# Expert down weights loaded by pairs of k tiles with whole rows, in a two-layer hybrid block on one core

### Which function is being tuned?

```python
def grouped_moe(h, w_router, router_bias, w_gate, w_up, w_down):
    ...
    combine = jnp.sum(jax.nn.one_hot(top_idx, N_EXPERTS, dtype=jnp.float32) * top_w[..., None], axis=1)
    hidden = jax.nn.silu(jnp.einsum('nd,edf->nef', tok, w_gate)) * jnp.einsum('nd,edf->nef', tok, w_up)
    hidden = hidden * combine.astype(h.dtype)[..., None]
    return jnp.einsum('nef,efd->nd', hidden, w_down).reshape(b, t, d)
```

### What was edited?

The load of a down chunk takes two of the four k tiles (256 rows of the expert's 512 by 1024 down matrix) with all 1024 columns, in contiguous runs of 4 KB. Before, it took all four k tiles and 512 of the columns, in runs of 2 KB. The down products of a chunk then fill both output banks, six matmuls each, and each bank is complete only in the second chunk. So both evictions wait for the second chunk's last matmul, and the wait for the banks to be free stands ahead of the first chunk's products alone. The number of matmuls, the order of sums in each bank and the sizes of all chunks stay. The transposes of rows and of the hidden values are written in another way and address the same elements.

```diff
                 def down(x_, s, q_):
                     w = moe_w_down[l, bass.ds(x_, 1)] if not isinstance(x_, int) else moe_w_down[l, x_:x_ + 1]
-                    load(q_, w.rearrange("e (k p) n -> p (e k) n", p=P)[:, :, 512 * s:512 * (s + 1)], 4)
+                    load(q_, w.rearrange("e (k p) n -> p (e k) n", p=P)[:, 2 * s:2 * s + 2, :], 2)
...
+                    row = flat(T[:, T_XROW + 2 * i:T_XROW + 2 * i + 2, :]).rearrange("s (k p) -> s k p", k=KT)
                     for hf in range(2):
                         for k in range(4):
-                            last = tp(bank[2 + hf][:, P * k:P * k + P], T[:, T_XROW + 2 * i + hf, P * k:P * k + P])
+                            last = tp(bank[2 + hf][:, P * k:P * k + P], row[:, 4 * hf + k, :])
                         last.then_inc(e["xt"], 1)
...
+                    hid = T[:, T_HID + x0 % 2, :].rearrange("s (k p) -> s k p", k=4)
                     for k in range(4):
-                        last = tp(bank[4 + x0 % 2][:, P * k:P * k + P], T[:, T_HID + x0 % 2, P * k:P * k + P])
+                        last = tp(bank[4 + x0 % 2][:, P * k:P * k + P], hid[:, k, :])
...
                         pe.wait_ge(s_lo, x_ * 6 + (K + c0 + t_ + 1))
-                        if x0:
-                            pe.wait_ge(e["y"], x_ * 2 + (e["n32"] + 2 * x0 + t_ - 1))
-                        w_hi, w_lo = hi_exp(C_, q), lo_view(C_, 4)
-                        for k in range(4):
-                            h_hi, h_lo = T_R[:, T_HT + i, P * k:P * k + P], T_R[:, T_HT_LO + i, P * k:P * k + P]
-                            mm(bank[6 + t_][:, :], h_hi, w_hi[:, k, :], start=(k == 0), stop=False)
-                            mm(bank[6 + t_][:, :], h_hi, w_lo[:, k, :], start=False, stop=False)
-                            last = mm(bank[6 + t_][:, :], h_lo, w_hi[:, k, :], start=False, stop=(k == 3))
+                        w_hi, w_lo = (v_.rearrange("p (k m) n -> p k m n", k=2) for v_ in (hi_exp(C_, q), lo_view(C_, 4)))
+                        for m in range(2):
+                            if x0 and not t_:
+                                pe.wait_ge(e["y"], x_ * 2 + (e["n32"] + 2 * x0 + m - 1))
+                            for k in range(2):
+                                h_hi, h_lo = (T_R[:, t0_ + i, P * (2 * t_ + k):P * (2 * t_ + k) + P] for t0_ in (T_HT, T_HT_LO))
+                                mm(bank[6 + m][:, :], h_hi, w_hi[:, k, m, :], start=(t_ + k == 0), stop=False)
+                                mm(bank[6 + m][:, :], h_hi, w_lo[:, k, m, :], start=False, stop=False)
+                                last = mm(bank[6 + m][:, :], h_lo, w_hi[:, k, m, :], start=False, stop=(t_ + k == 2))
                         last.then_inc(e["used"], 1)
...
                 def y_out(x_, x0, t_):
 
-                    act.wait_ge(e["used"], x_ * 6 + (e["n96"] + min(6 * x0 + 9, 6 * N_EXPERTS - 1) + t_))
+                    act.wait_ge(e["used"], x_ * 6 + (e["n96"] + min(6 * x0 + 10, 6 * N_EXPERTS)))
                     act.wait_ge(e["yst"][x0 % 2], x_ * 8 + (8 * (x0 - x0 % 2) + 16))
```

### Where does the old version spend its time?

One profiled execution on the slowest core, in us unless ns is written; L12 is line 12 of the kernel. 1 busy time (PEld: TensorE's weight loads), 2 busy tenths in 40 slices (PEclk: granted clock), 3 DMA queues, 4 the chain that ended last, 5 costly groups with the idle time before them and its releaser, 6 DMA issues.

```text
span 2266.9 us, 34015 instructions
## 1 busy us (share of the span) xinstructions
PE 2019.1 (89%) x13913; PEld 1596.4 (70%) x13913; DVE 1250.4 (55%) x1783; ACT 1034.4 (46%) x1394; POOL 380.1 (17%) x371
## 2 busy tenths in 40 slices
PE   5999879899988998979999849999998997999995
PEld 3786444457886887667777648786788896777774
DVE  2385102255445334368888654835554665788884
ACT  2334322332134333447777633274224454677772
POOL 3165000002330000011111021910232000011110
PEclk9999979869999999979999969999999998999997
DMA  9436776500001442259999936562000673799994
GB/s 272 120 106 158 222 216 192 186 1 2 2 2 56 95 109 75 75 183 380 386 389 393 328 127 108 98 137 56 2 3 2 144 192 112 281 393 392 393 393 149
DMA packets 248305, 392.82 MB, mean 173 GB/s; under 512 B 8046, under 2 KB 131204, under 8 KB 248048
## 3 DMA queue, kind: packets, MB, share of 16 engines
q1 hardware_dynamic: 232512, 339.76, 47.8%
q0 software_dynamic: 14640, 48.00, 5.9%
q10 hardware_dynamic: 1024, 3.22, 0.4%
HBM read 369.85 MB, written 21.10 MB: 172 GB/s over the span
## 4 chain that ended last, share of the span: by engine, by line
PE 67%; DMA 13%; DVE 9%; ACT 5%; issue 4%; POOL 1%; DVEq 0%; ACTq 0%; SPq 0%; POOLq 0%
PE bank L830 34%; DMA W<-in_moe_w_gate_dram 9%; PE bank L814 3%; PE bank L1361 3%; DVE W_R L2280 3%; PE bank L1362 2%; PE bank L1363 2%; PE bank L1087 2%; PE bank L1066 2%; PE bank L1166 2%; DMA W<-in_w_in_dram 2%; PE bank L1171 2%; PE bank L848 1%; PE bank L856 1%; PE bank L1148 1%
## 5 line engine op out<-in xcount | busy, mean ns | idle before, releaser
L830 PE MATMUL bank<-T_R 128*128 128x512 f32 (+1 forms) x1792 | 529.3, 363 | 55.5 <-POOL T_R L683 21.1
L2280 DVE TENSOR_TENSOR W_R<-W,T_R 128x2048 fp32r<-128x2048 f32 x192 | 431.2, 2287 | 8.3 <-ACT T_R L1792 6.1
L1792 ACT ACTIVATE T_R<-W 128x2048 fp32r<-128x2048 f32 x192 | 367.8, 1919 | 145.4 <-DMA W<-in_moe_w_gate_dram 56.9
L830 PEld LDWEIGHTS bank<-T_R 128*128 128x128 f32 x1792 | 334.9, 196 | 110.4 <-issue 30.9
L830 PE MATMUL bank<-T_R,W_R 128*128 128x512 f32 (+1 forms) x1088 | 387.1, 356 | 0.0
L1361 PE MATMUL bank<-T_R 128*128 128x512 f32 x512 | 209.1, 408 | 28.2 <-DVE W_R L2280 28.2
L830 PEld LDWEIGHTS bank<-T_R,W_R 128*128 128x128 f32 x1088 | 213.1, 196 | 27.7 <-issue 1.2
L1362 PE MATMUL bank<-W_R,T_R 128*128 128x512 f32 x512 | 202.4, 395 | 0.0
L1363 PE MATMUL bank<-T_R 128*128 128x512 f32 x512 | 202.4, 395 | 0.0
L814 PE MATMUL bank<-C,T 128*128 128x128 f32 (+2 forms) x731 | 120.9, 305 | 79.4 <-DVE T L2483 31.8
L814 PEld LDWEIGHTS bank<-C,T 128*128 128x128 f32 (+2 forms) x731 | 93.2, 155 | 131.7 <-DVE T L2483 32.7
(11 more groups left out here) (268 smaller groups left out, 3245.7 us busy)
## 6 DMA issues: line engine op xcount, KB each, us to landing
W<-in_w_in_dram SPq DMA_DIRECT2D x64, 1024.0 KB, 11.2
W<-in_moe_w_gate_dram SPq DMA_DIRECT2D x64, 1024.0 KB, 8.8
W<-in_moe_w_up_dram SPq DMA_DIRECT2D x64, 1024.0 KB, 8.4
W<-in_moe_w_down_dram SPq DMA_DIRECT2D x64, 1024.0 KB, 7.6
W<-in_w_ada_dram SPq DMA_DIRECT2D x48, 1024.0 KB, 9.4
y_rows<-T POOLq DMA_DIRECT2D x32, 512.0 KB, 6.5
W<-in_w_out_dram SPq DMA_DIRECT2D x8, 1024.0 KB, 6.2
W<-in_w_branch_na_dram SPq DMA_DIRECT2D x4, 1024.0 KB, 5.0
```

What stands on the lines that cost most here:

```text
L830: last = mm(bank[b][:, TOK - w_:TOK], a_, r_, start=(k == 0), stop=(k == n - 1))
L1792: sc.activation(flat(hi_exp(C_, q_x)), flat(w_view(C_, 4)), ACT.Copy).then_inc(s_hi, 1)
L2280: ve.tensor_tensor(flat(lo_view(C_, 4)), flat(w_view(C_, 4)), flat(hi_exp(C_, q_x)), ALU.subtract).then_inc(s_lo, 1)
```

### How long did it take before?

| | before |
|---|---|
| median of 3 runs | 2270.48 us (2269.93 to 2271.73) |
| the profiled execution's own time | 2268.65 us |
| its span in the profile | 2266.9 us |
| PE busy | 2019.1 us (89%) |
| DVE busy | 1250.4 us (55%) |
| ACT busy | 1034.4 us (46%) |
| DMA moved | 392.82 MB, 248305 packets, mean 173 GB/s |
| chain that ended last | PE 67%, DMA 13%, DVE 9%, ACT 5%, issue 4% |

### What did the forecast say?

The prediction took DMA to limit both expert stages, with TensorE close behind. From 2270.5 us it took off 11 us for merged packets and added 1.2 us for last evictions: 2261 us, range 2252 to 2271 us.

### What happened to the run time?

Change in run time: +0.71%.

| | before | after |
|---|---|---|
| median | 2271.11 us (2269.93 to 2273.74, 4 runs) | 2288.16 us (2284.26 to 2289.76, 4 runs) |
| the profiled execution's own time | 2268.65 us | 2288.5 us |
| its span in the profile | 2266.9 us | 2286.8 us |

The changed kernel is slower: the ratio is 1.0071, with a 95% interval of 1.0054 to 1.0088. The forecast was 2261 us, in the other direction.

A forecast was written before the change was run, and what follows sets the result against it.

The forecast's parts named there:

- DMA is the limit, TensorE close behind: Both expert stages: the two queues' packets took 90.6% and 13.8% of DMA engine time; TensorE waited 12.0 us in 11 waits.
- the bound: First gate chunk's low part: DMA time saved is kernel time saved up to TensorE's wait, about 1.1 us per expert.
- The first eviction and the split behind it move back by about 1 us: ScalarE: first eviction goes back about 1.3 us, next up chunk's split about 1 us, hidden behind VectorE's gate chunks.
- A merged pair of packets saves 14 ns: Down-weight loads: 512 merged pairs per expert save 0.45 us, about 0.4 us since shares add up to 104%.
- the term of 11 us: Saving from merged down-weight packets over 28 experts in the saturated stretches: 11 us.
- Behind each layer's last expert an eviction of 0.60 us is added: End of each layer's expert stage: one eviction no longer hidden, +1.2 us in all.
- The case named for the other side: 4 KB packets save nothing on reads and later evictions delay splits 0.3 us per expert: 2279 us; chance of slower 0.08.

### Why was the prediction wrong?

The main cause of the outcome: both evictions of an expert's output now wait for the last down product, and GpSimd issues the store behind them and the gather of token rows for a later expert behind the store. In the kernel before, a gather was issued at 1198.68 us and its rows were transposed from 1207.81 on. With the median of 8.8 us from issue to landing it landed at about 1207.5, an estimated slack of 0.3 us; between 1040 and 1270 us TensorE's weight loads already waited for the rows 6 times in 12 experts, 3.4 us in all. In the changed kernel the store is issued 3.7 us behind the start of the last down product (1199.78 to 1203.47), where it was 2.3 us (1195.48 to 1197.80), and the slack is gone. Eviction, store, gather, transposes and down products then form a loop of 19.3 us, against a period of 18.6 us before. Over the two stages TensorE waited 37.6 us for rows, where it was 6.3 us. Three runs show it. The old kernel with nothing changed but the later evictions took 1.0061 times as long (1.0036 to 1.0086), beside 1.0071 for the whole change. The changed kernel with the gather issued one expert earlier, ahead of the store, took 1.0006 (0.9985 to 1.0027). The same early gather in the old kernel took 0.9991 (0.9972 to 1.0010), so it gives back only what the change had taken. How the loss is shared between the layers is less clear: the later evictions alone lengthened layer 1 by 1.0 us and layer 2 by 8.9 in the profile, the whole change by 4.4 and 9.6.

Point by point:

- "DMA is the limit, TensorE close behind, and DMA time saved is kernel time saved up to TensorE's 1.1 us of wait per expert." This was right of the chain through the gate load, and incomplete. The 12.0 us in 11 waits are those of TensorE's weight loads; its matmuls stood still for 8.0 us in 12 waits, 0.7 us per expert, so the bound was put too wide. And a second chain, through the gather, was almost as long; its slack of some 0.3 us per expert can be read from the trace of the kernel before.
- "The first eviction and the split behind it move back by about 1 us, which stays hidden, since VectorE is busy with two gate chunks." This is the step that failed. It priced one follower of ScalarE, VectorE's splits, and left out the other, GpSimd's store and the gather behind it in the same instruction stream. For VectorE it was nearly right: it waited 1.2 us per expert for splits (14.7 us in 12 experts), with TensorE's wait for its result down to 1.4 us in all. But in the old kernel with the late evictions and the early gather 0.26% stays (0.10 to 0.41%). The later splits are a candidate for it (VectorE waited 5.3 us for splits between 1040 and 1270 us, where it was 1.9), but that is not shown: in the changed kernel with the early gather VectorE waited 4.6 us, and no loss was left to see.
- "A merged pair of packets saves 14 ns, 0.45 us per expert, 11 us in all." The price of 165 ns for a 4 KB packet came from the stores and gathers of the other queue. In the changed kernel's weight queue, 30,555 packets of 2 and 4 KB took 0.887 x 16 x 230 = 3264 us. By their 75.16 MB 6,144 are of 4 KB, and at 88.7 ns for each of the 24,411 others (3334 us over 37,604 in the kernel before) a 4 KB packet took 179 ns, as long as two of 2 KB (177 ns). In the changed kernel with the early gather the same sum gives 165 ns, so the figure depends on what the queues are doing, and the term of 11 us rests on a price that no run confirms. The timed difference between 4 KB and 2 KB runs, both with late evictions and early gather, was 0.20%, 4 to 5 us, with intervals that overlap, so a saving is not shown. The Trainium skill, in "DMA: Bandwidth & Descriptors", section "Why small descriptors are slow (HBM only)", gives a fixed overhead of about 3 cycles per packet beside one cycle for 32 bytes. That is an estimate of 131 cycles for 4 KB against 134 for two of 2 KB, 2.2%; these traces, at 165 and 179 ns, neither confirm it nor exclude it.
- "Behind each layer's last expert an eviction of 0.60 us is added, 1.2 us in all." This was too small to be told apart: from the 14th store to the gather of results, layer 1 took 31.5 us before and 30.1 after, layer 2 took 28.0 and 26.8.
- The case named for the other side had the right direction (2279 us, by later splits and no saving on packets) and the wrong carrier: what carried the loss was the gather.

What is not settled: in the changed kernel, putting both evictions ahead of the split took away TensorE's waits for rows (5.1 us in 3) and did not help the time (1.0068); with the early gather added it was 1.0031. The delay of the split and the place of the gather's transfers may both cost there, and the runs do not part them. Open too is what holds the rest of 0.26% in the old kernel with late evictions and early gather.

### What carries over to other kernels?

When an eviction or another producer moves later, list all that follow it, the DMA issues first, and then what stands behind each of them in the same engine's stream: here an independent gather stood behind a store, and 1.4 us of delay, with a slack of some 0.3 us, turned a period of 18.6 us into a loop of 19.3 us. For each DMA compare issue plus landing time with the start of its reader in the trace of the kernel before; with a slack of 0.3 us that DMA is all but a second critical path. A load layout that makes two outputs complete together, where one was complete half-way, gives up an overlap, and that price has to be set beside what the layout saves.

### What did the runs show of the hardware?

- In these stages a gather of 0.5 MB took 8.8 us to land at the median in the kernel before and 8.3 us in the changed one, 4.3 us at best, although its bytes at 390 GB/s are only 1.3 us. It shares the engines with the weight loads. The Trainium skill, in "DMA: Bandwidth & Descriptors", section "Queues, rings and completion order", says that each DMA engine takes its queues in turn, a packet at a time. The long landing beside a full weight queue agrees with that; no run here measured the gather on an idle queue.
- Merging 2 KB packets into 4 KB ones took 16,384 packets away. In the changed kernel a merged packet took 179 ns where the pair took 177, by the sum above; with the early gather added it was 165 ns. In the changed kernel the down loads landed sooner after their issue, 5.9 us at the median where it was 7.6, while the kernel became slower.
- A short pause can cost twice: in the old kernel with only the evictions later, the wait of TensorE for rows in layer 2 (until 1983.09 us) was followed by 3 us at a granted clock of 0.50 (1.2 GHz), with down products 0.43 us apart where they were 0.24 us apart ahead of the pause.
- GpSimd spent 2.82 us on a gather's issue before and 1.51 us after, at the median, with the same indices. What sets this was not tried.
